# A decoder layer on eight cores: the first stage ordered by positions, search loads placed ahead of their casts, and sixteen gate units done in the stage of branch B's keys

## The chip, the cores and the metric

The kernel runs on the 8 cores of one Trainium2 chip. Each core computes one sequence of the batch, with a copy of all weights, and no data goes between cores. The metric is the device time of the slowest core in microseconds.

## What is computed

One layer for x of 2048 rows by 1024, with 256 memory rows. In short:

```python
h = rms_norm(x, g_norm)                       # (2048, 1024)
proj = h @ w_in                               # split into:
(q_a, k_a, v_a, q_i, k_i, w_i, z_a, c_q, c_kv, k_rope, z_b, q_m, z_m, gate_logits)
# branch A: index = sum_h relu(q_i . k_i) * w_i, causal; the 256 best keys of each row; softmax over them
# branch B: q_b = rms_norm(rms_norm(c_q) @ w_uq); k_nope, v_b = rms_norm(c_kv) @ w_ukv; causal attention
# branch M: k_m, v_m = rms_norm(mem) @ w_mem_kv; 4 heads of attention over 256 memory rows
ys = [o_a * silu(z_a), o_b * silu(z_b), o_m * silu(z_m)]
branch = einsum('nbsw,nwd->nbsd', ys, w_branch)
gates = sigmoid(gate_logits.reshape(b, s, 3, 1024))
out = x + einsum('bsnd,nbsd->bsd', gates, branch) @ w_out
```

## The kernel before, in words

The program is a row of stages. Each stage is a set of generators, one for an engine and a part of the work. `run` weaves the generators of one engine into that engine's queue: each `yield` gives a position, mapped to between `lo` and `hi` of the part, and the lowest position goes next (ties by the order of the parts). With `lo` None the yields are positions themselves. The order in each queue is thus fixed ahead of time; semaphores hold the queues together, and a barrier of all five engines ends each stage.

**The first stage.** `sp_rows` loads 16 tiles of x and 2 of mem (128 rows, 512 KB each) into six buffers, `sp_first` five blocks of weights: the index keys (288 KB) and four of the index queries (512 KB each). `act_rows` squares each tile with a row sum (L387) and takes a logarithm and an exponential for each pair; `dve_rows` scales the tile to bf16 (L407); PE turns it in eight pieces (L374); ACT copies tiles 0, 3, 6, ... (L397) and DVE the other two of three (L412) into hT. On top of that run, in rounds of two row tiles, the index keys (`index_keys_stage`) and index queries (`index_queries_stage`): a product on PE (L322), scaling and rotation on DVE and POOL (L596 to L617), turning on PE (L482, L572), a copy on ACT (L493, L584). `const_stage` makes sine and cosine tables, `pool_first` casts the weights (L300).

**The search.** Sixteen steps of bisection find the threshold of each row: DVE counts nine tiles (L1332) and ACT five (L1278), in two groups each, and POOL computes the next midpoint of each group (L1289 to L1306). Woven in are 92 units of `plain_stage`, each eight matmuls on PE and a copy on ACT: values and silu paths, and 28 gate units of branch n = 0, whose tanh is written to HBM (`ga`, L841). `load_stage` brings weights in blocks of 512 KB through two staging buffers: SP issues the load (L261), POOL multiplies by the norm's gain and casts (L273). Its two generators have the same positions.

**Branch B's keys.** `latent_heads_stage` goes over 16 row tiles in 19 steps: a product into two PSUM banks, a square on ACT (L1569), a sum on DVE (L1608), logarithm and exponential on ACT (L1583, L1585), scaling on DVE (L1600, L1605), turning on PE (L1556), and a copy on ACT (L1575, ten tiles) or DVE (L1612, six). ACT also copies the values (L1571). `memory_stage`, woven in, makes keys and values of the memory in both banks of the last PSUM pair.

**The merge.** For 8 column blocks dc, 4 row blocks tc and 3 branches n: a branch product of four matmuls, a gate product of eight (unless the gate is held in `ga`: n = 0, dc < 7), tanh on ACT (L1912), gate times product on DVE (L1937), and for each group of three two additions on DVE (L1940, L1943). ACT writes the sum as bf16 (L1917). POOL meanwhile casts the weights of the block after next (L273, L271). `f_p` lets PE be two units ahead of DVE. A final product with w_out and the residual follows.

## Time and profile before

| | us |
|---|---|
| median of 3 runs | 1346.54 (1344.49 to 1414.91) |
| the profiled execution, its own time | 1344.01 |
| its span, slowest core (core 6) | 1342.8 |
| spans of the eight cores | 1337.0 to 1342.8 |
| mean granted TensorE clock, core 6 | 0.944 |

The stages that the change touches, from the span's start: the first stage to 98.8 us; the search 215.6 to 406.9, with the selection of keys and its barrier to 418.9; branch B's latent vectors 654.3 to 705.1, its keys 705.1 to 768.6; the merge 1073.4 to 1282.8, and the last product to the end. Busy shares of the span are PE 81%, DVE 68%, ACT 64%, POOL 27%; they are means over stages with different limits, so a stage is read by its own windows and by the chain of waits within it.

### The profile page before, as it was taken

The page shows a single profiled execution, that of the slowest core. Times are in us where ns is not written, and L with a number is a line of the kernel's source. Part 1 is how long each engine was busy: PE and PEld are TensorE (multiplying, and loading weights), DVE is VectorE, ACT ScalarE, POOL GpSimd, SP SyncE. Part 2 cuts the span into 40 slices and gives each one's busy share as a digit, 9 for nine tenths or more (in the row PEclk, how much of TensorE's full clock was granted, in tenths as well). Part 3 has the DMA queues.
Part 4 walks back from the last instruction along what each step waited for, and adds up shares of the span by engine and source line. Part 5 has one row for each costly group of instructions (what it writes and reads, how often), then busy time and mean ns, then how long its engine had stood idle before and what let it go on. Part 6 is the DMA issues. An engine that isn't in the chain of part 4 may idle for free.

```text
span 1342.8 us, 22817 instructions; the slowest of 8 cores (1337.0 to 1342.8 us)
## 1 busy us (share of the span) xinstructions
PE 1093.8 (81%) x6504; PEld 487.7 (36%) x6504; DVE 912.8 (68%) x1340; ACT 852.7 (64%) x1367; POOL 364.6 (27%) x630
## 2 busy tenths in 40 slices
PE   1778888998954977888886665799978699999999
PEld 1442333443322432222452333343323244444434
DVE  5658888988995657777577574686654656676533
ACT  4537887998992668999655656989936822222200
POOL 3244332243344660000225273000000413243200
PEclk9999998999987989999998787999988999999999
DMA  8303220134358320000114311000001335445755
GB/s 238 124 5 93 67 77 1 66 69 134 111 141 179 62 52 1 1 1 1 36 34 126 78 48 63 1 1 1 0 1 32 110 110 151 124 135 156 220 179 198
DMA packets 156152, 108.42 MB, mean 81 GB/s; under 512 B 35584, under 2 KB 138112, under 8 KB 155776
## 3 DMA queue, kind: packets, MB, share of 16 engines
q1 hardware_dynamic: 147392, 91.23, 25.5%
q10 hardware_dynamic: 8640, 15.73, 3.5%
q8 instruction: 58, 0.95, 0.3%
q14 instruction: 62, 0.51, 0.2%
HBM read 82.63 MB, written 19.92 MB: 76 GB/s over the span
## 4 chain that ended last, share of the span: by engine, by line
PE 59%; ACT 12%; DVE 12%; issue 10%; DMA 2%; POOL 2%; SPq 1%; DVEq 1%; ACTq 1%; POOLq 0%
PE bank L322 38%; PE bank L1003 7%; ACT sb_pT L938 4%; PE bank L1017 3%; PE bank L1026 2%; ACT sb_keep L1278 2%; PE bank L1194 2%; PE bank L1180 2%; DVE sb_keep L1231 2%; DMA sb_stg<-w_in 2%; PE bank L1028 1%; ACT sb_rec L941 1%; SPq L361 1%; DMA sb_keep<-x 1%; POOL sb_wb L273 1%
## 5 line engine op out<-in xcount | busy, mean ns | idle before, releaser
L938 ACT ACTIVATE sb_pT<-bank 128x1024 bf16<-128x1024 f32 (+1 forms) x336 | 285.4, 912 | 29.4 <-PE bank L1003 15.5
L322 PE MATMUL bank<-sb_wb,sb_hT 128*128 128x512 bf16 (+3 forms) x1024 | 197.6, 352 | 46.3 <-DVEq L79 35.3
L1332 DVE TENSOR_SCALAR_CACHE_REDUCE sb_keep<-sb_irow,sb_bmid 128x384 bf16<-128x384 f32 (+2 forms) x144 | 170.0, 1246 | 14.7 <-POOL sb_bmid L1295 13.0
L322 PEld LDWEIGHTS bank<-sb_wb,sb_hT 128*128 128x128 bf16 x1024 | 93.9, 102 | 135.0 <-issue 60.4
L273 POOL TENSOR_TENSOR sb_wg<-sb_stg,sb_gk 128x1024 bf16<-128x1024 f32 x24 | 49.1, 2058 | 319.6 <-DMA sb_stg<-w_in 233.3
L322 PE MATMUL bank<-sb_hT,sb_wg 128*128 128x512 bf16 x544 | 130.2, 383 | 0.0
L949 DVE TENSOR_TENSOR sb_pT<-sb_pT,sb_maskT 128x1024 bf16<-128x1024 bf16 (+3 forms) x160 | 96.3, 622 | 44.2 <-ACT sb_pT L938 43.4
L1912 ACT ACTIVATE sb_sg<-bank 128x512 f32<-128x512 f32 x68 | 40.6, 597 | 133.1 <-PE bank L322 132.9
L322 PE MATMUL bank<-sb_yT,sb_wbn 128*128 128x512 bf16 x384 | 94.2, 379 | 6.5 <-DVEq L79 3.4
L1003 PE MATMUL bank<-sb_qbT,sb_kbT 96*128 96x512 bf16 (+3 forms) x320 | 87.3, 355 | 14.2 <-ACT sb_pT L938 12.4
L273 POOL TENSOR_TENSOR sb_wb<-sb_stg,sb_gk 128x1024 bf16<-128x1024 f32 (+1 forms) x42 | 78.9, 1884 | 61.3 <-DMA sb_stg<-w_in 44.6
L1937 DVE SCALAR_TENSOR_TENSOR sb_tmpf<-sb_sg,bank 128x512 f32<-128x512 f32 x64 | 43.9, 686 | 72.4 <-PE bank L322 69.6
L1214 ACT ACTIVATE sb_keep<-bank 128x1024 bf16<-128x1024 f32 (+3 forms) x86 | 76.8, 917 | 22.4 <-PE bank L1180 21.5
L322 PE MATMUL bank<-sb_hT,sb_wb 128*128 128x512 bf16 x384 | 85.0, 379 | 6.4 <-ACT sb_kiT L830 5.9
L1017 PE MATMUL bank<-sb_pT,sb_vbu 128*128 128x512 bf16 (+3 forms) x320 | 86.0, 352 | 2.0 <-DVE sb_et L970 2.0
L1231 DVE TENSOR_SCALAR sb_keep<-bank 128x1024 bf16<-128x1024 f32 (+3 forms) x66 | 70.3, 1082 | 13.7 <-PE bank L1180 11.6
L322 PEld LDWEIGHTS bank<-sb_hT,sb_wg 128*128 128x128 bf16 x544 | 53.6, 98 | 65.1 <-issue 1.7
L1003 PE MATMUL bank<-sb_qaT,sb_kaT 64*128 64x512 bf16 (+3 forms) x320 | 58.3, 357 | 21.4 <-ACT sb_pT L938 19.6
L1278 ACT ACTIVATE sb_keep<-sb_irow,sb_bmid 128x1792 bf16<-128x1792 f32 (+2 forms) x48 | 70.0, 1457 | 4.2 <-POOL sb_bmid L1306 4.2
L1278 ACT ACTIVATE sb_keep<-sb_keep,sb_bmid 128x2048 bf16<-128x2048 f32 (+1 forms) x32 | 63.0, 1969 | 6.6 <-POOL sb_bmid L1306 5.6
L1180 PE MATMUL bank<-sb_kiT,sb_qiT 64*64 64x512 bf16 (+3 forms) x608 | 53.5, 377 | 12.9 <-DVE sb_keep L1231 8.2
L1026 PE MATMUL bank<-sb_pT,sb_qiT 128*64 128x512 bf16 (+3 forms) x320 | 60.5, 373 | 3.7 <-DVE sb_pT L949 3.0
(251 smaller groups left out, 1967.8 us busy)
## 6 DMA issues: line engine op xcount, KB each, us to landing
sb_stg<-w_in SPq DMA_DIRECT2D x64, 512.0 KB, 4.5
sb_keep<-x SPq DMA_DIRECT2D x16, 512.0 KB, 8.9
out<-sb_oo ACTq DMA_DIRECT2D x32, 256.0 KB, 4.9
ga<-sb_maskT SPq DMA_DIRECT2D x28, 256.0 KB, 2.1
sb_hg<-ga ACTq DMA_DIRECT2D x28, 256.0 KB, 3.4
sb_stg<-w_br SPq DMA_DIRECT2D x24, 256.0 KB, 3.1
sb_stg<-w_mem SPq DMA_DIRECT2D x8, 512.0 KB, 4.6
sb_stg<-w_out SPq DMA_DIRECT2D x8, 512.0 KB, 4.6
```

Of the source, the lines that this page charges most:

```text
L273: pool.tensor_tensor(out=dst_ap, in0=stg[k][:, 0:kch, 0:n], in1=gain[:, 0:kch].unsqueeze(2).to_broadcast([128, kch, n]), op=ALU.mult).then ...
L322: inst = pe.matmul(ps_ap, lhsT=lhs_of(kc), rhs=rhs_of(kc), start=(kc == 0), stop=(kc == kch - 1))
L938: act.activation(out=pT[n % NP][:, :, lo:hi], in_=pairs[n % 2][:, :, lo:hi], func=AF.Exp, scale=float(scale)).then_inc(at_p.s, 1)
L949: dve.tensor_tensor(out=pT[n % NP][:, :, lo:hi], in0=pT[n % NP][:, :, lo:hi], in1=mask.unsqueeze(1).to_broadcast([128, 2, hi - lo]), op=AL ...
L1003: inst = pe.matmul(ps[:, h, lo:hi], lhsT=kT_of(2 * b + h)[:, j * 128:(j + 1) * 128], rhs=qT_of(2 * b + h)[:, c * 512 + lo:c * 512 + hi], s ...
L1017: inst = pe.matmul(po[:, h, lo:hi], lhsT=vals[:, j, b, 64 * h:64 * h + 128], rhs=p_[:, h, lo:hi], start=start, stop=stop, skip_group_check ...
L1026: pe.matmul(po[h * 64:(h + 1) * 64, 0, lo:hi], lhsT=vals[:, j, 2 * b + h, :], rhs=p_[:, h, lo:hi], start=start, stop=stop, skip_group_chec ...
L1180: inst = pe.matmul(pairs[n % 3][o:o + 64, y, 0:w], lhsT=qiT[h * 64:(h + 1) * 64, hp, i * 128 + y * 64:i * 128 + (y + 1) * 64], rhs=kiT[h * ...
L1214: act.activation(out=rt[n % NR][:, :, 0:w], in_=pairs[n % 3][:, :, 0:w], func=AF.Relu).then_inc(ix_ra.s, 1)
L1231: dve.tensor_scalar(out=rt[n % NR][:, :, 0:w], in0=pairs[n % 3][:, :, 0:w], scalar1=0.0, scalar2=None, op0=ALU.max).then_inc(ix_rd.s, 1)
L1278: act.activation(out=ja[m % 2][:, 0:(i + 1) * 128], in_=row(i), func=AF.Sign, bias=mid[:, c:c + 1], scale=-1.0, accum_out=cnt[:, c:c + 1]) ...
L1332: dve.tensor_scalar(out=jv[r][:, 0:(i + 1) * 128], in0=row(i), scalar1=mid[:, c:c + 1], scalar2=0.0, op0=ALU.is_ge, op1=ALU.add, accum_out ...
```

## The change

**First stage.** All positions are now given in rounds: the products of round t stand at t on PE, and the other operations at fractions before and behind it. SP's queue becomes: constants, x tiles 0 and 1, the five weight blocks, x tiles 2 to 17. POOL casts all five blocks ahead of the tables. ACT copies each odd row tile and DVE each even one; PE waits for one tile at a time. DVE makes the sine and cosine arguments ahead of all scaling.

**Search.** The loads of zb, zm and ka get positions of their own for SP, each 0.03 of the stage ahead of the cast, from 0.20, 0.46 and 0.74 on (before: 0.28, 0.52 and 0.80 for both).

**Gate units.** The gate logits of branch n = 1 for the first four column blocks (16 units of eight matmuls) are computed in the stage of branch B's keys, copied without tanh to SBUF by ACT and written by ACT's queue to `gb`. Their weights are loaded and cast at the end of the stage before. In the merge ACT reads them back and takes the tanh from SBUF. The filler takes one PSUM bank, so the memory keys and values are made in halves in the other one. Three buffers for residuals (8 to 5) make room for the three read buffers.

```diff
         def evac_on_act(u):
-            return u % 3 == 0
+            return u % 2 == 1
 
         def wait_hT(e, i):
 
             k = sum(evac_on_act(x) for x in range(i + 1))
-            e.wait_ge(rx_act.s, k)
-            if i + 1 > k:
-                e.wait_ge(rx_dve.s, i + 1 - k)
+            if k > 0:
+                e.wait_ge(rx_act.s, k)
+            e.wait_ge(rx_dve.s, i + 1 - k)
+
+        def wait_tile(e, i):
+            if evac_on_act(i):
+                e.wait_ge(rx_act.s, i // 2 + 1)
+            else:
+                e.wait_ge(rx_dve.s, i // 2 + 1)
...
             def sp_rows():
+                yield -9.0
                 for t in range(N):
+                    if t == 2:
+                        yield -7.0
                     if t >= NX:
                         sp.wait_ge(rx_bf.s, t - NX + 1)
                     src = x_d[t * 128:(t + 1) * 128, :] if t < NT else mem_d[(t - NT) * 128:(t - NT + 1) * 128, :]
                     sp.dma_start(out=xin[t % NX][:], in_=src).then_inc(rx_ld[t % NX].s, 16)
-                    yield (t + 1) / (N + 3)
+
+            def turned(u, base):
+
+                if u == 2:
+                    return base + 0.3
+                return u // 2 - 1 + base + 0.4 * (u % 2)
 
             def pe_rows():
-                for t in range(N + 3):
-                    u = t - 3
-                    if u >= 0:
-                        if u == 0:
-                            pe.wait_ge(ident_ready.s, 2)
-                        pe.wait_ge(rx_bf.s, u + 1)
-                        if u >= 2:
-                            wait_hT(pe, u - 2)
-                        for b in range(8):
-                            inst = pe.matmul(pairs[2 + u % 2][:, b // 4, (b % 4) * 128:(b % 4 + 1) * 128], lhsT=rb[u % 3][:, b * 128:(b + 1) * 128], rhs=identb[:, :], start=True, stop=True)
-                        inst.then_inc(rx_tr.s, 1)
-                    yield (t + 1) / (N + 3)
+                for u in range(N):
+                    yield turned(u, 0.2) if u > 1 else -1.1
...
+            def act_squares():
+                for m in range(N // 2):
+                    yield m - 1.85
+                    for t in (2 * m, 2 * m + 1):
...
+            def act_turned():
+                for u in range(1, N, 2):
+                    yield turned(u, 0.25) if u > 1 else -1.0
...
+            def dve_scaled():
+                for v in range(N):
+                    yield v // 2 - 1.5 + 0.4 * (v % 2)
...
+            def dve_turned():
+                for u in range(0, N, 2):
+                    yield turned(u, 0.3) if u > 0 else -1.05
...
             def pe_keys():
+                yield -0.5
                 w = pe_weight("ki")
                 for t in range(N):
-                    wait_hT(pe, 2 * t + 1)
+                    yield t + 0.0
                     if t >= 1:
                         pe.wait_ge(kx_out.s, t)
                     for a in range(2):
                         i = 2 * t + a
+                        wait_hT(pe, i)
                         inst = pe_mm(X[:, a, :], lambda kc: hT[:, kc, i * 128:(i + 1) * 128], lambda kc: w[:, kc, 0:72], 8)
                     inst.then_inc(kx_x.s, 1)
-                    yield (t + 0.5) / (N + 1)
+                    yield t + 0.4
                     pe.wait_ge(kx_bf.s, t + 1)
...
             def pe_queries():
+                yield -0.4
                 w = pe_weight("qi")
                 for t in range(N + 1):
+                    yield t + 0.3
                     if t < N:
                         wait_hT(pe, 2 * t + 1)
                         if t >= 1:
...
                             i = 2 * t + a
                             inst = pe_mm(X[:, a, :], lambda kc: hT[:, kc, i * 128:(i + 1) * 128], lambda kc: w[:, kc, 0:512], 8)
                         inst.then_inc(iq_x.s, 1)
-                    yield (t + 0.3) / (N + 1)
+                    yield t + 0.65
...
-                run(part(const_stage(), -0.3, 0.13), part(rows_stage(pk), 0.0, 0.85), part(tables_stage([(CI, SI, 0, 8, None)]), 0.14, 0.15),
-                    part(first_weights_stage(pk), 0.05, 0.25), part(index_keys_stage(pk, CI, SI, kiT, wall[:], wabs, wsgn, eyes, sgn_x, sgn_y), 0.38, 1.13),
-                    part(index_queries_stage(pk, CI, SI, wabs, qiT), 0.40, 1.15))
+                rows, turned = rows_stage(pk)
+                run(part(const_stage(), -12.0, -1.6), part(rows, None, None), part(turned, None, None), part(tables_stage([(CI, SI, 0, 8, None)]), -0.9, -0.8),
+                    part(first_weights_stage(pk), None, None), part(index_keys_stage(pk, CI, SI, kiT, wall[:], wabs, wsgn, eyes, sgn_x, sgn_y), None, None),
+                    part(index_queries_stage(pk, CI, SI, wabs, qiT), None, None))
...
+            def apart(name, lo):
+
+                gens, leave = load_stage([name])
+                return (({"sp": gens["sp"]}, leave, lo, lo + 0.2), ({"pool": gens["pool"]}, leave, lo + 0.03, lo + 0.23))
...
-                part(load_stage(["zb"]), 0.28, 0.42), part(load_stage(["zm"]), 0.52, 0.66), part(load_stage(["ka"]), 0.8, 0.92),
+                *apart("zb", 0.20), *apart("zm", 0.46), *apart("ka", 0.74),
...
+        def filler_stage(N, w_of, bank, bufs):
+
+
+            def pe_filler():
+                for k in range(N):
+                    yield (k + 0.5) / N
+                    if k == 0:
+                        pe.wait_ge(fl_w.s, 1)
+                    else:
+                        pe.wait_ge(fl_out.s, k)
+                    pe_mm(bank, lambda kc: w_of(k // 4)[:, kc, :], lambda kc: hT[:, kc, (k % 4) * 512:(k % 4 + 1) * 512], 8).then_inc(fl_mm.s, 1)
+
+            def act_spill(k):
+                act.wait_ge(fl_out.s, k + 1)
+                act.dma_start(out=gb_d[:, k, :], in_=bufs[k % 3]).then_inc(fl_spill[k % 3].s, 16)
+
+            def act_filler():
+                for k in range(N):
+                    yield (k + 0.9) / N
+                    act.wait_ge(fl_mm.s, k + 1)
+                    if k >= 3:
+                        act.wait_ge(fl_spill[k % 3].s, 48 + 16 * (k // 3))
+                    act.activation(out=bufs[k % 3], in_=bank, func=AF.Copy).then_inc(fl_out.s, 1)
+                    yield (k + 1.2) / N
+                    act_spill(k)
+                for k in range(3):
+                    act.wait_ge(fl_spill[k].s, 48 + 16 * ((N - 1 - k) // 3 + 1))
+
+            return {"pe": pe_filler(), "act": act_filler()}, lambda: None
...
             def pe_memory():
-                yield 0.3
+                yield 0.2
                 w = pe_weight("km")
                 for a in range(2):
-                    inst = pe_mm(X[:, a, :], lambda kc: memT[:, kc, a * 128:(a + 1) * 128], lambda kc: w[:, kc, 0:512], 8)
-                inst.then_inc(mk_x.s, 1)
+                    yield 0.2 + 0.12 * a
+                    if a == 1:
+                        pe.wait_ge(mk_hb.s, 1)
+                    pe_mm(X, lambda kc: memT[:, kc, a * 128:(a + 1) * 128], lambda kc: w[:, kc, 0:512], 8).then_inc(mk_x.s, 1)
                 pe_weight_done("km")
...
             def act_memory():
-                yield 0.35
-                act.wait_ge(mk_x.s, 1)
-                act.wait_ge(kr_rot.s, 1)
                 for a in range(2):
-                    act.activation(out=sq[a], in_=X3[:, 4 * a:4 * a + 4, :], func=AF.Square).then_inc(mk_sq.s, 1)
-                yield 0.45
-                act.wait_ge(mk_ss.s, 2)
-                n = ac_inc(act.activation(out=rs[:], in_=ss[:], func=AF.Ln, bias=epst[:], scale=1.0 / 128))
-                act.wait_ge(ac.s, n)
-                act.activation(out=rs[:], in_=rs[:], func=AF.Exp, scale=-0.5).then_inc(mk_rs.s, 1)
-                yield 0.65
-                act.wait_ge(mk_v.s, 1)
-                act.activation(out=vmu, in_=X3.rearrange("p (a h) d -> p a h d", a=2), func=AF.Copy).then_inc(mk_vout.s, 1)
-                yield 0.85
-                act.wait_ge(mk_tr.s, 1)
-                act.activation(out=kmT, in_=X[:].rearrange("p a (b t) -> p (a b) t", b=2), func=AF.Identity, scale=GC_KM)
+                    yield 0.22 + 0.12 * a
+                    act.wait_ge(mk_x.s, a + 1)
+                    act.wait_ge(kr_rot.s, 1)
+                    act.activation(out=sq[a], in_=X3, func=AF.Square).then_inc(mk_sq.s, 1)
...
+                        part(load_stage([], [(win_d[0:1024, C_G + 1024 + dc * 128:C_G + 1024 + (dc + 1) * 128], 8, 128, fw[dc], GK_NORM, fl_w if dc == 3 else None, None) for dc in range(4)]), 1.0, 1.1),
...
+                        part(filler_stage(16, lambda dc: fw[dc], pairs[3][:, 0, :], [qbT[:, 5 + k // 2, (k % 2) * 1024:(k % 2 + 1) * 1024].bitcast(F32) for k in range(3)]), 0.08, 0.95))
...
+            raw = [m for m, (dc, tc, n) in enumerate(units) if n == 1 and dc < 4]
+            own_gate = [m for m in range(len(units)) if m not in held]
+            rank = {m: r for r, m in enumerate(own_gate)}
+            fresh = [m for m in own_gate if m not in raw]
...
                     if m in fresh:
-                        r = fresh[m]
+                        r = fresh.index(m)
                         if r >= 2:
-                            pe.wait_ge(f_s.s, r - 1)
+                            pe.wait_ge(f_s.s, rank[fresh[r - 2]] + 1)
                         pe_mm(banks[r % 2][:, 0:512], lambda kc: wg[dc % 2][:, n, kc, :], lambda kc: hT[:, kc, tc * 512:(tc + 1) * 512], 8).then_inc(f_g.s, 1)
...
             def act_held(u):
-                if u >= 3:
-                    act.wait_ge(f_p.s, held[u - 3] + 1)
-                act.dma_start(out=hg[u % 3][:], in_=ga_d[:, u, :]).then_inc(held_ld[u % 3][0], 16)
+                if u < len(held):
+                    if u >= 3:
+                        act.wait_ge(f_p.s, held[u - 3] + 1)
+                    act.dma_start(out=hg[u % 3][:], in_=ga_d[:, u, :]).then_inc(held_ld[u % 3][0], 16)
+                if u < len(raw):
+                    if u >= 3:
+                        act.wait_ge(f_s.s, rank[raw[u - 3]] + 1)
+                    act.dma_start(out=hr[u % 3][:], in_=gb_d[:, u, :]).then_inc(raw_ld[u % 3][0], 16)
...
+                    if m in rank:
+                        s = rank[m]
+                        if s >= 3:
+                            act.wait_ge(f_p.s, own_gate[s - 3] + 1)
+                        if m in raw:
+                            k = raw.index(m)
+                            act.wait_ge(raw_ld[k % 3][0], raw_ld[k % 3][1] + 16 * (k // 3 + 1))
+                            src = hr[k % 3][:]
+                        else:
+                            r = fresh.index(m)
+                            act.wait_ge(f_g.s, r + 1)
+                            src = banks[r % 2][:, 0:512]
+                        act.activation(out=sg[s % 3][:], in_=src, func=AF.Tanh, scale=0.5).then_inc(f_s.s, 1)
```

## Rows read from the trace of the kernel before

**Rows 1.** The page's part 4, the chain that ended last by engine.

```profile
PE 59%; ACT 12%; DVE 12%; issue 10%; DMA 2%; POOL 2%; SPq 1%; DVEq 1%; ACTq 1%; POOLq 0%
```

**Rows 2.** Windows of the first stage: busy us by engine, PEclk, DMA share, GB/s.

```profile
0.00:37.00 37.00, 6.89 (x57) 5.49 (x58) 19.32 (x36) 19.54 (x35) 11.10 (x12) 1.00 0.86 242
37.00:56.00 19.00, 14.57 (x135) 9.48 (x134) 12.73 (x33) 9.82 (x24) 5.97 (x10) 0.94 0.46 142
```

**Rows 3.** Timeline of the first stage, two waits for loads: start, length.

```profile
26.56 1.06 ACT L387 ACTIVATE sb_keep<-sb_keep 128x1024 bf16<-128x1024 f32 x1 [3.57 <-DMA sb_keep<-x]
...
29.59 2.14 POOL L300 TENSOR_TENSOR sb_wb<-sb_first,sb_gk 128x1024 bf16<-128x1024 f32 x1 [2.55 <-DMA sb_first<-w_in]
```

**Rows 4.** The chain of the first stage, query products and start of the second stage.

```profile
44.28 3.61 PE bank L322 x16
...
56.08 4.05 PE bank L322 x16
...
88.50 4.15 PE bank L322 x32
...
98.77 0.10 POOL sb_bctr L1151
```

**Rows 5.** Timeline of PE, one round of the first stage.

```profile
63.48 3.62 PE L322 MATMUL bank<-sb_wb,sb_hT 128*128 128x512 bf16 x16
...
68.32 0.38 PE L572 MATMUL bank<-sb_identb,sb_iqhb 128*128 128x128 bf16 x4 [0.44 <-ACT sb_qiT L584]
...
70.02 0.61 PE L374 MATMUL bank<-sb_identb,sb_rb 128*128 128x128 bf16 x8 [0.69 <-DVE sb_rb L407]
70.49 3.61 PE L322 MATMUL bank<-sb_wb,sb_hT 128*128 128x512 bf16 x16
```

**Rows 6.** Waits of the search, 216 to 404 us: total us, times, longest.

```profile
POOL sb_wb L273 <- DMA sb_stg<-w_in: 33.6, 8, 8.5
...
DVE sb_keep L1332 <- POOL sb_bmid L1295: 13.0, 7, 4.2
ACT sb_keep L1278 <- POOL sb_bmid L1306: 9.8, 6, 3.0
```

**Rows 7.** Windows of the search, a full one and one of a load.

```profile
296.00:306.00 10.00, 10.00 (x48) 4.51 (x47) 9.88 (x17) 10.00 (x15) 2.71 (x13) 1.00 0.18 68
...
316.00:326.00 10.00, 9.09 (x41) 3.63 (x39) 6.25 (x13) 7.05 (x11) 3.32 (x8) 1.00 0.73 162
```

**Rows 8.** The chain of the search, a weight load of branch B.

```profile
313.88 6.46 DMA sb_stg<-w_in
```

**Rows 9.** Window of the stage of branch B's keys.

```profile
703.00:768.00 65.00, 41.31 (x237) 21.18 (x237) 44.67 (x68) 37.79 (x80) 27.67 (x17) 0.79 0.37 97
```

**Rows 10.** Timeline of branch B's keys: POOL, PE, ACT.

```profile
719.55 1.90 POOL L273 TENSOR_TENSOR sb_wb<-sb_stg,sb_gk 128x1024 bf16<-128x1024 f32 x1 [0.69 <-DMA sb_stg<-w_mem]
...
725.17 3.62 PE L322 MATMUL bank<-sb_wb,sb_memT 128*128 128x512 bf16 x16
...
731.30 1.11 ACT L1575 ACTIVATE sb_kbT<-bank,sb_gk 96x1024 bf16<-96x1024 f32 x1
```

**Rows 11.** Window of one column block of the merge.

```profile
1128.00:1153.00 25.00, 24.48 (x114) 10.99 (x113) 16.83 (x21) 6.88 (x12) 8.76 (x7) 1.00 0.51 138
```

**Rows 12.** Timeline of the merge: a gate unit, additions without and with a cast.

```profile
1081.98 1.89 PE L322 MATMUL bank<-sb_hT,sb_wg 128*128 128x512 bf16 x8
...
1082.79 0.69 DVE L1943 TENSOR_TENSOR sb_macc<-sb_macc,sb_tmpf 128x512 f32<-128x512 f32 x1
...
1102.17 2.20 DVE L1943 TENSOR_TENSOR sb_macc<-sb_macc,sb_tmpf 128x512 f32<-128x512 f32 x1
...
1105.11 1.89 PE L322 MATMUL bank<-sb_yT,sb_wbn 128*128 128x512 bf16 x8 [0.52 <-DVE sb_macc L1937]
```

**Rows 13.** The page's part 6, DMA issues: KB each, us to landing.

```profile
ga<-sb_maskT SPq DMA_DIRECT2D x28, 256.0 KB, 2.1
sb_hg<-ga ACTq DMA_DIRECT2D x28, 256.0 KB, 3.4
```

169 lines of the change are left out of this document (96 added, 73 removed).

## The prediction

> **What bounds the kernel now.** I read the page first. Its chain puts 59% of the span on PE and 12% each on ACT and DVE [rows 1], so no engine bounds the whole and the kernel has to be taken stage by stage, the stages being separated by barriers. The change touches four: the first stage (0 to 98.8 us), the threshold search (215.6 to 406.9 us, with the selection to 418.9 behind it), the keys of branch B (705 to 768.6 us) and the merge (1073.4 to 1282.8 us).
>
> In the first stage the table of windows shows DMA moving 242 GB/s with PE busy 6.9 of 37 us, then PE at 14.6 of 19 us [rows 2]. The loads come first and PE rules later. The chain shows the query products of the eight rounds: round 1 begins at 44.28, round 2 only at 56.08, and the last ends at 92.6 [rows 4]. Between is a hole of 11.8 us where about 7 would do. In steady state a round lasts 7.01 us (63.48 to 70.49), of which PE waits 0.44 us for ScalarE's copy of the turned queries and 0.69 us for DVE's scaled row tile [rows 5].
>
> In the search three engines are near full: in a typical 10 us PE 10.00, DVE 9.88 and ACT 10.00 [rows 7]. PE can run only eight units ahead of ACT, and after 316 us it does no better than ACT. The waits show why all three are late: POOL sits 33.6 us behind weight loads, and behind POOL wait DVE (13.0 us) and ACT (9.8 us) for the new midpoints [rows 6]. The chain walks through one of these loads for 6.46 us [rows 8], and in the window of that load ACT falls to 7.05 of 10 us [rows 7].
>
> In the keys of B nothing is full: PE 41.3, DVE 44.7, ACT 37.8 of 65 us at a granted clock of 0.79 [rows 9]. It is a loop of latencies from PE to ACT to DVE and back. The merge is the opposite: PE is busy 24.5 of 25 us at clock 1.00, DVE 16.8, ACT 6.9 [rows 11].
>
> **Part 1, the first stage.** The diff replaces fractions of the stage by positions in rounds. SP now issues x tiles 0 and 1, all five weight blocks, and then the other tiles; before, weights and tiles alternated. The total bytes stay. The fifth block's cast began at 29.59, by when 5.5 MB had been asked for ahead of it [rows 3]; at 242 GB/s [rows 2] that is 22.7 us of transfer and an offset of 6.9 us. In the new order the last weight is the 3.4th MB, lands near 21 and is cast by 23. Tiles 2 and 3 land near 25.5 (square of tile 5, before: 26.56 [rows 3], so tile 2 is late against its old 13.8).
>
> Round by round, in the new order of each queue: squares of tiles 2 and 3, table load, logarithm and exponential to 28.7; two scalings on DVE to 30.2; DVE's part of the keys of round 0 to 31.3; on ACT the squares of tiles 4 and 5 come before the copy of tile 3, which ends at 34.8; DVE's copy of tile 2 ends at 35.3 and its query part of round 0 at 36.8. Round 1 of the queries thus starts at 37 instead of 44.3. PE has been mostly waiting since 31, so I let this product run like the cold ones, 1.5 us longer. Round 2, which now wants only the ordinary work of a round, begins at 45.5 instead of 56.1.
>
> From there a round: after the query product PE turns keys, row tile and first half of queries (0.8 us), then ACT must copy the row tile (1.0) and the half (0.6) before the second half may be turned (1.7 with handing over), then 0.8 of PE: 3.3 + 3.45 = 6.75 us against 7.01. I take 6.9. The last query product begins at 45.5 + 5 x 6.9 = 80.0 instead of 89.2; rounds 6 and 7 have no row tiles before (5.8 us each), and now they do, which is in this sum. The tail behind it, 6.1 us [rows 4], is unchanged. **-9 us.** The bounds: -3, where the hole only moves (round 2 at 51.5), and -14, where the product of round 1 is warm and rounds last 6.4.
>
> **Part 2, the search.** Each of twelve loads is issued 0.03 of the stage (5.7 us of 190) ahead of its cast on POOL; before, load and cast had the same place, so POOL waited for the whole transfer, 4.7 to 7.4 us. A transfer of 6.46 us [rows 8] leaves about 1 us. One load (0.56) falls right ahead of an update of POOL (0.5625) whose cast follows at once, and waits nearly all; the update behind it is then 4 us late, which DVE's other group (5.3 us of counts) covers. SP's loads are now ahead of spills of gates; each issue takes 0.4 us and a spill has four buffers to hide it. The casts stay, 12 x 1.9 us, and fit between updates (2.2 + 1.9 of 5.3 us). What is next to end last is ACT, 5.5 us in every 10.97 of evacuations and counts: it can regain only its own waits, 9.8 us, not POOL's 33.6 nor DVE's 13.0. I leave 2.8 for casts that still come late: **-7 us**, bounds -3 (two long waits stay on the chain) and -10.
>
> **Part 3, sixteen gate units.** In the merge 16 x 8 matmuls of branch n = 1 go, in the first four column blocks. Eight take 1.73 us start to start (the row's 1.89 holds the latency [rows 12]), so PE loses 27.7 us. Their gates come back by 16 reads of 256 KB on ACT's queue, issued two groups (8.6 us) ahead of a landing of 3.4 us [rows 13]; the tanh stays on ACT, which is idle most of the time. DMA goes from 138 GB/s [rows 11] to some 235 in these blocks, less than the 242 of [rows 2].
> Next late is DVE: five operations a group of three units, 0.69 us each, four groups a block, 13.8 us, against PE's new 17.3 (80 matmuls). When POOL casts, an addition takes 2.20 us instead of 0.69, and before, with PE at 24.2 us, that cost one stall of 0.52 [rows 12]. With less slack it costs about 1.9 in each of blocks 1 to 3 (+4.2 us), and the handing over of two PSUM banks 0.1 us a group (+1.6). Merge: -27.7 + 5.8 = **-22**, bounds -15 (DVE stretched to 20 us a block) and -27.
> The Trainium skill, "SBUF — State Buffer", section on the port shared by VectorE and GpSimd, says that an operation with two SBUF inputs waits out a whole GpSimd instruction; DVE's 2.20 for 0.69 agrees. By that rule half of the additions of a shortened block meet a cast, an estimate of 4 us a block in place of the 3 seen, and the merge would give -18.
>
> In the keys stage the 16 units come on top. PE: 16 x 1.73 = 27.7 us. A step of the stage has on PE 0.86 (product) + 0.45 (turning) + 1.73 = 3.05 us at full clock and lasted 3.45. Two things pay for it: PE has the room, and its own part of the loop gets quicker if it stays at full clock (0.79 mean before [rows 9]). ACT is what grows: a copy (0.50) and then, since it waits for its own copy before it issues the write, 0.55 more, each step. Its loop is then copy and issue 1.05, square 0.5, values 0.5, turned keys 1.02 (the row's 1.11 holds the overlap [rows 10]), logarithm and exponential 0.64: 3.7 us in the 10 steps where ACT takes the turned keys, 3.1 in the six where DVE does. Mean 3.5: about as before. Thus the filler is nearly hidden and I put it at +1.
> The memory keys now use one bank, in halves: four pieces for two, with their handings over, +2. The weight of the memory keys is asked for at 0.2 instead of 0.3 of the stage, while POOL's fourth cast ends at 721.5 [rows 10]: PE would stand there 2 us, +2. The tail: behind the last turning PE has one more unit (1.73), ACT a copy (0.6), an issue (0.35) and a landing of 2.1 [rows 13], +4. In the stage ahead four loads and casts (7.6 us of POOL) come before a memset of 3.5 us; POOL was done at 689.5 and DVE ends the stage at 704.9, so they fit, for +1 of disturbed DVE. Together **+10**. Bounds: +2, and +32, the 27.7 with nothing hidden and the tail. The nearest row is the block of 16 matmuls that this loop already takes at one place (3.62 us [rows 10], which held two steps 7.9 us instead of 6.9). Since that block is seen to cost 1 us, I stay near the low end.
> The Trainium skill, "TensorE: Matmul & The Clock Gate", says that the array's clock falls to 1.2 GHz when PE idles and comes back under load; the stage's mean of 0.79 [rows 9] agrees. By that rule alone the clock gives back up to 8.7 us of the 41.3 PE is busy, as an estimate; I count none of it beyond the step above, as ACT sets the step.
>
> **Sum.** The profiled execution took 1344.0 us (span 1342.8), 2.5 below the median 1346.5 of the three runs. 1344.0 - 9 - 7 - 22 + 10 = 1316. The median of another set should lie about 1 higher: **1317 us**, 29.5 below, 2.2%. A measurement of this kernel tells about 2% (26.9 us, 1319.6) from no change, so this forecast stands right at the edge.
>
> **Rivals.**
> A. *The merge meets DVE.* If POOL's casts stretch more additions, a block lasts 20 us instead of 19.4 and the later ones as well, and if at the same time the hole of the first stage only moves: -3 - 7 - 15 + 10 = -15, 1329. For: DVE would be busy over 90%. Against: the casts end within the first 13 us of a block. Chance 0.24.
> B. *The filler isn't hidden.* PE takes its queue in order; if each of the 16 units stands ahead of a product that the loop waits for, at the present low clock it costs 3.4 us rather than 1.73, 55 us in all and 4 of tail, against 32 that the other places give (3 if the hole moves, 7, 22): 1344 + 59 - 32 = 1371, slower than before. It decides from the point where a unit's exposed time exceeds 2 us. For: the clock of 0.67 in parts of the stage. Against: the block of sixteen ran at full clock in 3.62 us [rows 10]. Chance 0.04. Half exposed (+20 in the stage) gives 1327, counted with A.
> C. *More comes back.* Rounds of 6.4 us, all of ACT's 9.8 us, a merge at 17.6 us a block: -14 - 10 - 26 + 5 = -45, 1300. Chance 0.14.
> D. *The new order does not do what it says*: the loads of the search are held on SP behind a spill that waits for ACT and land no earlier than before. The 7 us of part 2 go, the rest stays: 1324. Against: the spill ahead of each load was always evacuated at about the load's own place. Chance 0.08.
>
> **How the numbers follow.** The forecast itself, 1309 to 1323, has 0.50; A 0.24, B 0.04, C 0.14, D 0.08. The range 1302 to 1335 leaves out B and half of C. Faster by over 2% (below 1319.6): C, three quarters of the forecast and a little of D: 0.54. Slower by over 2% (above 1373.5): half of B, 0.02. Within: 0.44.
>
> **What the profile after would show.** Part 1: round 1 of the queries at 37 us, round 2 at 45, second stage at 89 to 90; a wait of DVE or PE for tiles near 25 if loads are late. Part 2: POOL's wait for weight loads below 12 us, ACT's for midpoints below 3, the search 184 us long. Part 3: in the keys stage steps of about 3.5 us, clock near 1.0, ACT over 50 of 74 us busy, the stage ending on the last write; in the merge blocks 0 to 3 at 18 to 19.5 us with DVE over 85% busy, blocks 4 to 7 at 24.85. I would be wrong if the step of the keys stage went above 4 us, if PE waited for DVE at each group of the merge, or if the first stage's hole survived.

## The result, and the profile after

The changed kernel is faster by 1.1%: ratio of the runs 0.9886 (95% interval 0.9863 to 0.9908). Its undisturbed runs took 1328.5 to 1331.6 us; executions in which one die ran at a lower clock than the other are left out of every ratio here. The profiled execution took 1330.7 us (span 1329.5, core 5) against 1344.0 (span 1342.8, core 6). The forecast was 1317: the gain is 13 to 15 us, half of the 29.5 forecast. The time lies inside the range (1302 to 1335) but outside the band of the forecast itself (1309 to 1323), close to the 1329 of rival A; and a change of 1.1% is below the 2% that was given the larger chance.

The slowest core is another one in each kernel, and single cores differ by 4 us and more in one stage. So the stages are compared as medians over the eight cores of the profiled execution, in us. A stage is measured from one marked instruction near its start (in branch A and the keys of B the first square, in the latent vectors the first scaling, then the first product) to the next stage's:

| | before | after | difference | forecast |
|---|---|---|---|---|
| first stage to the end of the selection | 421.1 | 404.9 | -16.2 | -16 |
| branch A, heads and attention | 236.6 | 237.8 | +1.2 | 0 |
| latent vectors of B | 46.6 | 47.2 | +0.6 | +1 |
| keys of B | 60.3 | 74.0 | +13.7 | +9 |
| queries of B to attention M | 305.1 | 303.4 | -1.7 | 0 |
| merge | 209.4 | 196.4 | -13.0 | -22 |
| last product | 60.0 | 60.2 | +0.2 | 0 |
| span | 1338.8 | 1323.2 | -15.6 | -28 |

The windows of two of these stages on core 5, the latent vectors and the keys of B (length, busy us of PE, PEld, DVE, ACT, POOL, PEclk, DMA share, GB/s):

```profile
639.30:691.60 52.30, 45.08 (x336) 30.07 (x336) 30.09 (x80) 26.04 (x128) 24.43 (x24) 0.89 0.38 84
691.60:767.20 75.60, 62.43 (x361) 30.35 (x362) 44.17 (x65) 47.46 (x100) 27.70 (x17) 0.92 0.46 140
```

Against [rows 9] PE is at 62 of 76 us instead of 41 of 65, and the clock has risen to 0.92; the stage is full on no engine and still 14 us longer. The POOL column of the latent stage holds the four new casts.

**First stage.** The chain, query products of rounds 1, 2, 3 and 7, and the start of the second stage:

```profile
38.32 5.05 PE bank L325 x16
...
46.61 3.45 PE bank L325 x16
...
53.21 3.50 PE bank L325 x16
...
79.67 3.45 PE bank L325 x16
...
89.62 0.10 POOL sb_bctr L1176
```

The hole of [rows 4] is gone: 44.28 has become 38.32, 56.08 has become 46.61, the stage ends at 89.62 instead of 98.77. What sets a round now (6.65 us against the 7.01 of [rows 5]) stands on ScalarE and then on PE:

```profile
56.92 0.38 ACT L512 ACTIVATE sb_kiT<-bank 128x256 bf16<-128x256 f32 x1 [0.60 <-PE bank L501]
...
57.36 1.02 ACT L414 ACTIVATE sb_hT<-bank 128x1024 bf16<-128x1024 f32 x1
...
58.64 0.42 PE L325 MATMUL bank<-sb_wb,sb_hT 128*128 128x72 bf16 x8 [0.48 <-ACT sb_hT L414]
```

PE's wait for DVE's scaled tile is no more; it waits 0.48 us for ACT's copy of the row tile.

**Search.** The waits, 207 to 395 us:

```profile
POOL sb_wb L274 <- DMA sb_stg<-w_in: 17.0, 8, 5.1
...
DVE sb_keep L1357 <- POOL sb_bmid L1320: 2.4, 2, 2.0
```

Against [rows 6], POOL waits half as long for loads, DVE 2.4 us for midpoints instead of 13.0, and ACT's row for midpoints (9.8 us) is missing: it no longer waits for them at all. But 9.8 us was the slowest core's wait. On the eight cores of the kernel before, ACT waited 4.8 to 9.8 us for midpoints (median 5.7) and the search lasted 185.6 to 191.3 us (median 187.3); in the changed kernel no core waits more than 0.5 us, and the search lasts 180.9 to 181.6 us (median 181.1).

**Merge.** One shortened block and one later one:

```profile
1118.90:1139.80 20.90, 18.19 (x81) 7.38 (x80) 16.53 (x21) 6.95 (x13) 8.30 (x7) 1.00 0.75 218
1160.70:1185.60 24.90, 24.38 (x114) 10.90 (x112) 16.73 (x21) 7.08 (x12) 8.38 (x7) 1.00 0.49 139
```

The four shortened blocks last 25.9, 21.8, 20.9 and 20.9 us on this core, where PE has 17.3 us of matmuls. The first of them differs from core to core, from 22.5 to 28.5 us. In the later ones PE is full as in [rows 11]. The chain at the merge's start, and at the start of a block:

```profile
1071.04 0.39 ACTq L1988
1071.46 6.72 DMA sb_hr<-gb
...
1119.36 1.95 DVE sb_macc L2038
1121.40 2.21 DVE sb_macc L2041
...
1126.11 1.57 DVE sb_macc L2038
```

Here is most of the missing gain. The first raw gate is asked for when the merge begins and lands 6.7 us later on core 5 (5.1 to 8.6 us on the eight cores), and with only two product banks PE cannot go on without it: behind it come ACT's table load of 1.28 us, two tanh and DVE's product, and PE's fourth branch product waits 3.92 us. At each block's start both additions are stretched, and PE stands behind DVE:

```profile
1118.86 4.20 POOL L274 TENSOR_TENSOR sb_wg<-sb_stg,sb_gk 128x1024 bf16<-128x1024 f32 x2 [7.45 <-PE bank L325]
...
1124.12 0.68 DVE L2035 SCALAR_TENSOR_TENSOR sb_tmpf<-sb_sg,bank 128x512 f32<-128x512 f32 x1
...
1124.35 3.01 PE L325 MATMUL bank<-sb_yT,sb_wbn 128*128 128x512 bf16 x12 [2.01 <-DVE sb_macc L2035]
```

The same matmuls waited 0.52 us before the change [rows 12]; now it is 2.01. Even in groups without a cast (from 1131.97 to 1136.53, 4.56 us) PE loses about 0.23 us of the 4.33 that its matmuls take; that this is the handing over of a bank is argued here and borne out by the run with six banks. DVE is busy 16.5 of 20.9 us, 79%: it is a loop of waits, not a full engine.

### The profile page after: what moved, and what is told of

Its sections match the earlier page's. It is cut to its first block, busy times and chain, and to the rows that moved or that the text cites. A ratio compares the mean times of both kernels' runs of the same rounds, so it can differ in the third digit from the quotient of the medians.

```text
span 1329.5 us, 22963 instructions; the slowest of 8 cores (1320.9 to 1329.5 us)
## 1 busy us (share of the span) xinstructions
PE 1097.0 (83%) x6504; PEld 484.8 (36%) x6504; DVE 915.5 (69%) x1338; ACT 865.7 (65%) x1390; POOL 370.9 (28%) x634
## 4 chain that ended last, share of the span: by engine, by line
PE 57%; ACT 13%; DVE 11%; issue 11%; DMA 3%; POOL 2%; SPq 1%; DVEq 1%; ACTq 1%; POOLq 0%
PE bank L325 36%; PE bank L1027 7%; ACT sb_pT L962 4%; PE bank L1041 3%; PE bank L1050 2%; DVE sb_keep L1256 2%; PE bank L1219 2%; PE bank L1205 2%; ACT sb_keep L1303 1%; PE bank L1052 1%; ACT sb_rec L965 1%; DMA sb_keep<-x 1%; DMA zm<-sb_kiT 1%; DMA sb_stg<-w_mem 1%; DVE sb_rec L986 1%
## 5 line engine op out<-in xcount | busy, mean ns | idle before, releaser
L325 PE MATMUL bank<-sb_wb,sb_hT 128*128 128x512 bf16 (+3 forms) x1024 | 201.5, 354 | 55.4 <-DVEq L80 34.9
L973 DVE TENSOR_TENSOR sb_pT<-sb_pT,sb_maskT 128x1024 bf16<-128x1024 bf16 (+3 forms) x160 | 97.1, 627 | 47.2 <-ACT sb_pT L962 46.4
L325 PE MATMUL bank<-sb_yT,sb_wbn 128*128 128x512 bf16 x384 | 97.2, 389 | 16.7 <-DVE sb_macc L2035 8.2
L325 PE MATMUL bank<-sb_hT,sb_wg 128*128 128x512 bf16 x416 | 99.9, 384 | 0.0
L1239 ACT ACTIVATE sb_keep<-bank 128x1024 bf16<-128x1024 f32 (+3 forms) x86 | 76.8, 917 | 22.4 <-PE bank L1205 20.9
L2010 ACT ACTIVATE sb_sg<-bank 128x512 f32<-128x512 f32 x52 | 31.0, 597 | 83.0 <-PE bank L325 80.7
L1303 ACT ACTIVATE sb_keep<-sb_irow,sb_bmid 128x1792 bf16<-128x1792 f32 (+2 forms) x48 | 74.3, 1549 | 0.0
L985 DVE RECIPROCAL sb_rec<-bank 64x512 f32<-64x512 f32 x12 | 40.3, 3357 | 32.3 <-PE bank L1041 32.3
```

Source lines behind the costliest of these rows:

```text
L325: inst = pe.matmul(ps_ap, lhsT=lhs_of(kc), rhs=rhs_of(kc), start=(kc == 0), stop=(kc == kch - 1))
L973: dve.tensor_tensor(out=pT[n % NP][:, :, lo:hi], in0=pT[n % NP][:, :, lo:hi], in1=mask.unsqueeze(1).to_broadcast([128, 2, hi - lo]), op=AL ...
L1239: act.activation(out=rt[n % NR][:, :, 0:w], in_=pairs[n % 3][:, :, 0:w], func=AF.Relu).then_inc(ix_ra.s, 1)
L1303: act.activation(out=ja[m % 2][:, 0:(i + 1) * 128], in_=row(i), func=AF.Sign, bias=mid[:, c:c + 1], scale=-1.0, accum_out=cnt[:, c:c + 1]) ...
```

## The experiments

**The three parts, each alone on the kernel before.** The edits are the hunks of the diff for the first stage, for the search's loads, and for the units with their merge.

> The kernel before with the new order of the first stage alone. Theory (the stages add up): the stage ends at 89.6 us instead of 98.8 as in the changed kernel, and the whole falls by 9 us, to 1335 (ratio 0.993). Rival (a stage that ends earlier is paid for in a lower granted clock of a later stage, as the 4.2 us lost in the heads of branch A of the changed kernel could mean): the stage ends 9 us earlier, but the whole falls by 5 us or less, to 1339 or more, with a granted clock of 0.83 again in the 50 us that followed the search's selection by 50 us.

Measured: ratio 0.9946 (0.9928 to 0.9963), -7.2 us. The way to the end of the selection shortens by 8.2 us in the median of the cores. The interval reaches from -5.0 to -9.7 us, from the rival's 5 to beyond the theory's 9, so the runs alone do not decide between them. The stages speak against the rival: branch A behind it lasts 237.4 us in the median, 0.8 longer than before.

> The kernel before with the search's weight loads issued ahead of their casts, alone. Theory of the prediction (only ScalarE's own waits for midpoints, 9.8 us, can come back, and two casts still come late): -7 us, 1337. Reading of the changed kernel's trace: -10 us, 1334, all of ScalarE's 9.8 us. Rival (the loads stand in another order on the queue and cost elsewhere what they give): -3 or less. In each case the first stage and the merge are as before.

Measured: 0.9948 (0.9932 to 0.9964), -7.0 us; to the end of the selection -6.7. The forecast's own -7 rather than the -10 read from one core. No core waits more than 0.5 us for midpoints here either, so the forecast's 2.8 us for late casts are not there: the gain is near to what ACT had waited on a median core (5.7 us).

> The kernel before with the sixteen gate units moved into the keys of branch B, alone. Prediction: keys and the stage ahead of it +10, merge -22, so -12 us, 1332. Theory from the changed kernel's trace: keys stage +12, the stage ahead +1.5, merge -11, so +2.5 us, 1346.5, and if the 4.2 us of low clock in the heads of branch A belong to this part, 1350; if they are chance or belong to another part, they are absent here.

Measured: 0.9998 (0.9983 to 1.0013): nothing. Keys of B +13.9 (74.2 us), merge -14.7 (194.7). The product of the three ratios is 0.9892, against 0.9886 for the whole change: the parts add up, and all of the gain is the first two parts'. The 4 us that core 5 loses in branch A can be put to no part: the median of the cores is +1.2, and in the kernel with part 3 alone, which changes nothing ahead of that stage, it lasts 236.0 to 239.9 us on the eight cores. On core 5 of the changed kernel the granted clock is 0.83 from 450.8 to 500.8 us, on five others 0.90. That does not show the clock to be the cause: in the kernel before, the same stretch (468 to 518 us) was granted 0.80 to 0.90 on the eight cores, and the stage lasted 236.0 to 236.9 us on all of them.

**Six product banks.** The banks of the last product are free during the merge.

> The changed kernel with six PSUM banks instead of two for the merge's branch products, nothing else. Theory: what the merge failed to give are PE's waits for VectorE to empty one of two product banks (0.54 us in every group of three units, more when VectorE's additions are stretched, and the whole start, where the first gate lands after 6.7 us). With six banks PE runs up to six units ahead: blocks 0 to 3 take 17.5 to 18.5 us each after a first one of about 22, instead of 25.9, 21.8, 20.9, 20.9, the later blocks 24.3 instead of 24.85, and the whole falls by about 14 us against the changed kernel, to 1316. Rival: VectorE is the bound by itself (five operations of 0.69 us and 2.8 us of stretching a block, after a start that waits for the first load): blocks of 19.5 us or more, and no more than 6 us gained, 1325.

```diff
-                    if m >= 2:
-                        pe.wait_ge(f_p.s, m - 1)
-                    pe_mm(banks[2 + m % 2]...
+                    if m >= 6:
+                        pe.wait_ge(f_p.s, m - 5)
+                    pe_mm(banks[2 + m % 6]...
```

Measured: 0.9813 (0.9790 to 0.9837), 1320 us, merge 181.3 us in the median: 15.1 less than in the changed kernel. The two banks were the wait, as the theory had it; the later blocks too take 24.2 us instead of 24.9. By the ratios the whole gains 10 us, less than the 14 forecast: the slowest core of the profiled execution, core 3, needs 188.1 us for the merge. What is left, on core 3, the largest wait of ACT and of DVE in 1071 to 1150 us:

```profile
ACT sb_mT L2015 <- DVE sb_macc L2041: 33.5, 15, 3.6
...
DVE sb_tmpf L2035 <- ACT sb_sg L2010: 14.5, 15, 4.2
```

ACT's queue holds the copy of the last group's sum between the two tanh of a group, so ACT waits for DVE's sum and DVE then for ACT's tanh. (Core 1, whose merge takes the median's time, has 31.4 and 13.3 us of the same waits; what makes core 3 slower than it stays open.)

**Without the casts that nothing uses.** The merge loads and casts all 24 gate blocks, of which 11 are never multiplied (7 of them in the kernel before too).

> The changed kernel (two product banks) without the eleven gate weight blocks that the merge loads and casts on GpSimd and never multiplies: branch 0 in the first seven column blocks and branch 1 in the first four. Theory (the stretched additions are GpSimd's casts): in blocks 1 to 3 one cast of 1.9 us is left of three, the additions stretched at a block's start lose some 2 of their 2.8 us, and blocks last 18.8 to 19.5 instead of 20.9 us; later blocks 24.5 instead of 24.85. In all -6 us, 1325. Rival (the stretching has another cause, such as DMA traffic into the same memory): additions of 1.95 and 2.2 us stay at the start of blocks 1 to 3 and the time changes by less than 2 us.

```diff
             for n in range(3):
+                if (n == 0 and dc < 7) or (n == 1 and dc < 4):
+                    continue
```

Measured: 0.9832 (0.9809 to 0.9855), 1324.7 us; merge 189.8, -6.6. Where one cast stands instead of two in a row, the timeline (core 0) shows one long addition and one nearly normal one:

```profile
1115.87 1.90 POOL L274 TENSOR_TENSOR sb_wg<-sb_stg,sb_gk 128x1024 bf16<-128x1024 f32 x1 [9.93 <-PE bank L325]
1116.38 1.94 DVE L2043 TENSOR_TENSOR sb_macc<-sb_macc,sb_tmpf 128x512 f32<-128x512 f32 x1
...
1118.42 0.91 DVE L2046 TENSOR_TENSOR sb_macc<-sb_macc,sb_tmpf 128x512 f32<-128x512 f32 x1
...
1121.84 0.69 DVE L2043 TENSOR_TENSOR sb_macc<-sb_macc,sb_tmpf 128x512 f32<-128x512 f32 x1
...
1135.00 4.20 POOL L274 TENSOR_TENSOR sb_wg<-sb_stg,sb_gk 128x1024 bf16<-128x1024 f32 x2 [11.03 <-PE bank L325]
1135.50 1.94 DVE L2043 TENSOR_TENSOR sb_macc<-sb_macc,sb_tmpf 128x512 f32<-128x512 f32 x1
1137.55 2.20 DVE L2046 TENSOR_TENSOR sb_macc<-sb_macc,sb_tmpf 128x512 f32<-128x512 f32 x1
```

That block lasts 19.1 us, from 1115.87 to 1135.00. The next two were forecast at no more than 19.5 and take 20.4 (before this edit some 20.9). The forecast forgot that the casts are for the block after next, and from the fifth block on two of its gate weights are needed, so two casts in a row are left. This makes a comparison within one kernel: one gate cast, and the additions take 1.94 and 0.91 us and the block 19.1; two casts, and they take 1.94 and 2.20 and the block 20.4. The stretching is POOL's casts. It is not all of the 6.6 us: the first block too is shorter, 22.5 to 26.3 us on the eight cores against 22.5 to 28.5, some 2.4 us in the median. Fewer loads stand beside the first gate's read there, but that this is the reason was not tried alone.

**The first gates read earlier**, by SP at the start of the last attention stage, into buffers of their own.

> The changed kernel with the first two groups' gates read during the last attention stage instead of at the merge's start; nothing else. Theory: the 6.7 us from issue to landing of the first raw gate stood on the chain at the merge's start, and block 0 lasts about 20 us instead of 25.9, so -5.5 us, 1325. Rival: block 0 is late for another reason (the table load and the two-bank loop between PE and VectorE, the clock of 0.87), and no more than 2 us come back.

Measured: 0.9861 (0.9845 to 0.9877), 1327.9 us; merge 192.1, -4.3. The first block takes 19.7 to 21.3 us on the eight cores. The wait was on the chain, but not all of its 6.7 us come back.

**Banks, casts and ScalarE's order together**, and then **all four edits.**

> The changed kernel with six product banks, without the unused casts, and with ScalarE's queue in another order in the merge: both tanh of a group ahead of the copy of the last group's sum and of the reads, where the copy stood between them. In the run with six banks VectorE waited 14.5 us of 78 for ScalarE's tanh and ScalarE 33.5 us for VectorE's sum. Theory: this loop and the stretching are what was left in blocks 0 to 3, which then run at PE's 17.3 us a block behind a start of 9 us: merge 182 us instead of 188, the whole 6 to 8 us below the run with six banks, 1313. Rival: VectorE's own work and the first load bound these blocks, and the time stays within 2 us of 1320.

```diff
-                    if n == 1 and m > 1:
+                    if n == 2 and m > 2:
                         u_ = m // 3 - 1
                         act.wait_ge(f_m.s, u_ + 1)
...
-                    if n == 1:
+                    if n == 2:
                         act_held(m // 3 + 2)
```

On DVE a wait was added that the new order makes necessary: the second product of a group waits until the last group's sum is done.

Measured: 0.9757 (0.9733 to 0.9781), 1313.3 us, merge 177.7 us (forecast 182), 177.6 to 177.7 on all eight cores. Against the run with six banks that is 3.6 us of the merge; how they part between the casts and the order was not tried.

> The kernel of the run with banks, casts and order, and besides the first two groups' gates read during the attention stage before. Theory: the start of the merge loses its wait of 6.9 us for the first read, so that VectorE follows PE from the first unit; since PE ran ahead on six banks during that wait and was filled for most of it, only about 3 us of it come back: 1310. Rival: 6 us, if PE's run-ahead had ended early in the wait.

Measured: 0.9750 (0.9728 to 0.9773), 1312.4 us, merge 177.6. With six banks the early read gives nothing that can be told: PE's run-ahead covers the wait, more of it than I had thought. Two shortened blocks, core 0:

```profile
1077.30:1094.60 17.30, 17.25 (x80) 7.83 (x81) 13.34 (x19) 6.50 (x12) 2.91 (x2) 1.00 0.42 131
1094.60:1111.90 17.30, 17.20 (x80) 7.86 (x81) 14.12 (x21) 7.01 (x14) 4.43 (x4) 1.00 0.65 192
```

80 matmuls in 17.3 us: PE without a gap, the value that the forecast began from.

**What the units cost where they are, and what they are worth.**

> The changed kernel with the sixteen gate units, their copies and their writes left out of the keys stage; the merge still reads sixteen blocks of 256 KB, of other gates, so its output differs and its work is the same. The four loads of the units' weights and the memory keys in halves stay. The prediction's split of the keys stage was: the units nearly hidden +1, their tail +4, halves and weights +4. Reading of the trace (sixteen steps of 3.97 instead of 3.45 us, PE without a gap in most of them): the units cost about 4 in the steps and 4 in the tail, the rest 4. By the reading the stage takes 67.5 us instead of 75.6 and the whole falls by 8, to 1323; by the prediction 70.6 and 1326; if PE has to do them one after the other with the loop, as in the rival of the filler that isn't hidden, by 20 or more.

```diff
-                        part(filler_stage(16, ...), 0.08, 0.95))
```

Measured: 0.9818 (0.9798 to 0.9837), some 1321 us. Keys of B 63.6 us instead of 74.0 (before: 60.3), by the table's measure, which begins some 2 us later than the expectation's. The units cost 10.4 us, more than either expectation had; halves and weights 3.3.

> The kernel before with the new first stage, the search's loads ahead, and the merge's edits (six product banks, unused gate weights not cast, ScalarE's order, first gates early), but without the sixteen units in the keys stage. It asks what the units are worth once the merge can take them. Theory: blocks 0 to 3 take 24.3 instead of 17.3 us, 27.7 back, and the keys stage and the one ahead give 13 us: 1312 + 27.7 - 13 = 1326. Rival (a gain of the merge's edits alone): 1314 or less, and the units are worth nothing in either merge.

Measured: 0.9858 (0.9838 to 0.9878), 1327.8 us. Merge 205.3 against 177.6 with the units: exactly the 27.7 us of PE. Keys 60.5. So part 3 as a whole (units, their weights, memory keys in halves) is worth 14 us in the repaired merge and nothing in the one it came with.

**The units' place in the keys stage.**

> The kernel with all the merge's edits (six banks, no unused casts, ScalarE's order, first gates early), with the sixteen units at 0.04 to 0.86 of the keys stage instead of 0.08 to 0.95. Theory: the stage's tail (unit, copy, write, 6.1 us after the last turning instead of 2.1) is then covered by the last two steps, -3.5 us, 1309. Rival: units closer together lengthen the steps by as much and nothing is gained, 1312.

Measured: 0.9845 (0.9826 to 0.9865), 1325.8 us, keys 86.9 us: 13 us slower than the kernel it came from. Theory and rival are both wrong. The timeline of PE, core 5, shows why:

```profile
761.02 1.89 PE L325 MATMUL bank<-sb_hT,sb_qbT 128*128 128x512 bf16 x8 [2.73 <-ACT sb_qbT L1716]
...
762.75 1.03 PE L325 MATMUL bank<-sb_wukv,sb_qbT 128*128 128x512 bf16 x4
...
763.61 0.61 PE L1586 MATMUL bank<-sb_identb,sb_bhhb 128*96 128x128 bf16 x8
```

In this kernel as in the changed one PE's queue goes turning, unit, product. What differs from the middle of the stage on is the copy that a unit waits for (there is one bank for units). In the changed kernel ACT makes it ahead of the step's own work, here the square of the step's product (core 5, ACT and PE):

```profile
747.79 0.59 ACT L1716 ACTIVATE sb_qbT<-bank 128x512 f32<-128x512 f32 x1
748.26 0.60 ACT L1599 ACTIVATE sb_bhsq<-bank 128x512 f32<-128x512 f32 x1
...
748.52 1.89 PE L325 MATMUL bank<-sb_hT,sb_qbT 128*128 128x512 bf16 x8
```

With the units at 0.04 to 0.86 the copy stands behind the square, the values, the turned keys and the exponential of the product that PE has just made (core 5, ACT):

```profile
757.78 0.60 ACT L1599 ACTIVATE sb_bhsq<-bank 128x512 f32<-128x512 f32 x1 [4.34 <-PE bank L325]
...
760.28 0.60 ACT L1716 ACTIVATE sb_qbT<-bank 128x512 f32<-128x512 f32 x1
```

So the unit at 761.02 waits for that whole chain, and the next product waits for the unit. The five steps concerned, from one turning to the next, take 7.1, 6.1, 7.5, 6.2 and 7.5 us, where the changed kernel has 5.3, 5.3, 3.0, 3.5 and 3.9: together 13 us.

> The kernel with all the merge's edits and the sixteen units one whole step of the keys stage earlier, at 0.0244 to 0.8944 instead of 0.08 to 0.95, so that on PE each unit still stands behind a step's turning and ahead of the next product, and on ScalarE each copy where it stood. Theory (what the run with 0.04 to 0.86 lost, 13 us, is the order in the two queues: from the middle of the stage each unit stood ahead of its step's product, waiting for a copy that stood behind that same step's work): the order being kept, steps last as before and the stage ends one step's tail earlier, keys 70.5 us instead of 73.8, the whole 1309 or a ratio of 0.9725. Rival (it is the closeness of the units, or the first unit's coming into the cold start of the stage, that costs): keys 74 us or more, the whole 1312 or above.

```diff
-  ..., 0.08, 0.95))
+  ..., 0.0244, 0.8944))
```

Measured: 0.9745 (0.9728 to 0.9762), 1310.7 us, keys 72.0 us. The order kept, the stage shortens by 1.8 us of the 3.3 expected: the tail behind the last turning falls from 6.1 us or more to between 3.4 and 4.5, but the step with the first memory product takes 5.8 to 7.2 us instead of 4.8 to 5.5. The 13 us are absent. The spacing of the units is the old one in this run as well, so it rules out that the early first unit costs the time; that it is the order and not the closeness by itself rests on the rows above. In the ratio this kernel can't be told from the one without this edit; it is 2.5% below the kernel before and 1.4% below the changed one.

## Why the prediction was right, and where it was wrong

**Part 1, -9: right, with two small errors that cancel.** 9.15 us on the slowest cores, 8.2 in the median of the cores and 7.2 in the runs with the part alone. Round 1 came at 38.3 (forecast 37), its product cold at 5.05 us (forecast 4.95), the last product at 79.67 (80.0). Round 2 came at 46.6 (forecast 45.5), 1.1 us late, and five rounds of 6.6 us instead of 6.9 gave it back. The order of events was the forecast's: the hole is filled, and ACT's copy of the row tile sets the round.

**Part 2, -7: the mechanism right, the number in part by luck.** Alone it gave 7.0; together with part 1 the cores' median gives 16.2 against the 16 forecast. Of three waits only ACT's shortens the stage, as the prediction said, and POOL's waits (17.0 us and not below 12: eight loads still arrive up to 5 us late) cost nothing more. But the term was put together from two wrong numbers. ACT's 9.8 us was the wait of the slowest core, where the median of the eight is 5.7; and of the 2.8 us taken off for casts that still come late nothing was found: ACT waits at most 0.5 us, and core 6, which had waited 9.8, shortens its search by 10.3. That 9.8 - 2.8 is near what a median core had to give is chance. The search is 181 us long, not 184.

**Part 3, -12 for keys and merge: wrong; it is worth nothing.** Two terms were mis-sized.

The larger one is the merge's 5.8 us of new waits beside PE's 27.7: they are 14.7 in the changed kernel (27.7 - 13.0) and 13.0 with part 3 alone. The prediction counted 1.9 us a block for stretched additions and 0.1 us a group for handing over. Measured are 0.23 us a group for the handing over, 2.7 us for stretching in a block of 20.9 (the rest of its 3.6 us over PE's 17.3; the four additions that meet a cast grow by 1.25, 1.51, 0.87 and 0.22 us), and a start that it did not have at all: it wrote that reads are issued two groups ahead of a landing of 3.4 us [rows 13], which is true of all but the first two, issued at the merge's start and landed after 6.7. Before the change PE was busy in that time with gates of its own; the change took exactly that work away. The common root is the depth of two banks. The prediction priced it as a handing over; six banks gave 15.1 us. DVE was not over 85% busy either, but at 79%. Rival A had the mechanism, at -15 for the merge; its other half, a hole that moves, did not come.

The keys stage was put at +9 and measured +13.7. Of this, halves and weights are 3.3 (forecast 4), right as a sum. The units are 10.4 against a forecast of 1 in the steps and 4 in the tail. The tail is as forecast: from the last turning to the next stage it is 6.1 us, against 2.5 before (medians of the cores). The steps are not. ACT's loop was put at 3.5 us, and the eleven steps without a memory product last 3.56 in the median of the cores. But this was held to be "about as before", and before the change such steps lasted 3.0, as they do in the run without the units; the 3.45 that the prediction compared with is core 6's mean of all its steps, two of 5.3 us with a memory product [rows 10] among them. The same mean hid what sixteen matmuls cost that loop: two steps with them take 7.8 us against 6.0 and not 6.9, so the row that spoke for the low end was read too low, too. Eleven steps by 0.54 us are 5.9, and with 3.7 of tail that makes 9.6 of the 10.4. Of the signs, the clock (0.92) was not near 1.0, and ACT was busy 47.5 of 75.6 us, not over 50 of 74.

Of the rivals, A came nearest in time (1329) for half of its reason. B's order, each unit ahead of a product, is in the changed kernel too, where a unit costs a step without a memory product 0.5 us and not 3.4; the run with the units at 0.04 to 0.86 shows what it costs when the unit also waits for a late copy, 13 us in half a stage. C had one of its terms: all of ACT's waits for midpoints went. D did not come: part 2 alone gave its 7 us.

**The Trainium skill**, "SBUF — State Buffer", says in its section on who interferes with whom that an operation with two SBUF inputs and a GpSimd instruction that reads SBUF exclude each other for a whole instruction; the prediction took -18 for the merge from it as an estimate. The rows agree with it in kind: the additions, with two SBUF inputs, take 1.94 us beside a cast of 1.90, against 0.69 without one, and the gated products, with one input in PSUM, stay at 0.68 in the rows shown. The estimate's 4 us a block, for half of the additions, are what the block from 1118.90 shows: four of eight additions grow, by 3.9 us in all. The merge was worse than the estimate all the same, since this was only one of three waits. Of the rule in the Trainium skill, "TensorE: Matmul & The Clock Gate", Part 1, that the clock comes back under load, the keys stage shows the fact (0.79 to 0.92, and 0.82 in the run without the units, from 701 to 767 us on core 5). The prediction counted no gain from it, and no run here parts one from the rest; ACT's square takes 0.58 to 0.60 us in all 32 of its runs from 693 to 813 us.

## What to carry to other kernels

Work taken off a full engine is worth its time only if that engine can run on: before the move, count how many units it may be ahead of its consumers (here two banks, and a first read issued at the start) and give it that depth together with the move. For a filler in a latency loop, look at every step for what it waits for: here PE's unit waits for the copy of the last one, and that copy must not stand behind the step's own work on ACT. A spacing of 0.0513 instead of 0.0544 of the stage moved it there and cost 13 us. And for stages of a program on eight cores, read the median of the cores: the slowest core's trace was off by 3 us in one stage of each kernel (before: 424.4 against 421.1 to the end of the selection; after: 240.9 against 237.8 in branch A), and a wait that is read on it (ACT's 9.8 us) may be twice what most cores have.

## What the runs showed that was not expected

One stage on the eight cores of one execution can differ by 4.5 us (branch A in the changed kernel: 236.4 to 240.9), with the mean granted clock of 50 us in it at 0.83 on two, 0.86 on one and 0.90 on five. In the kernel before that clock ran from 0.80 to 0.90 and the stage differed by 0.9 us only. What decides either stays open.

The read of 256 KB that lands in 3.5 us in the midst of the merge takes 5.1 to 8.6 us at its start, by core, beside three more reads and the stage's first weight loads. Whether it is the traffic or the start itself was not tried alone.
